# Every second tile of two expert tables as plain float32 in an eight-core encoder block on Trainium2

### Which function is being tuned?

```
def peer_ffn(x, w_q, sub_keys, u_emb, v_emb):
    q = (xb @ w_q).reshape(128, 8 heads, 2, 128)
    s = einsum('thpd,hpnd->thpn', q, sub_keys)
    sv, si = top_k(s, 16)
    cv, ci = top_k(all 16 x 16 sums of sv[0], sv[1], 16)
    e = i1 * 128 + i2                       # 16384 experts
    gate = softmax(cv)
    act = gelu(einsum('thkd,td->thk', u_emb[e], xb))
    return einsum('thk,thkd->td', gate * act, v_emb[e])
```

### What was edited?

Even units are still split, all of them by ScalarE and VectorE. Odd units of both tables are multiplied as they were loaded, as plain float32, with `h2T` (U) or `W` (V) as the other operand. GpSimd makes no low parts; it keeps `gate_early` and what it does before the tables. ScalarE makes a high part for even units alone. There are four high buffers, each for a split unit, so the high part is still made up to 8 units ahead. `h2T` has to live as long as U, so the slot on its place (176.125) moves from the slots that come in after the gates (now 4) to those that come in after U (now 4), and `rT` moves to the place of the fifth high buffer.

```diff
-GATE_SLOTS = 5
-H2_SLOTS = 3
-HIGHS = 5
-AHEAD = HIGHS + 3
+GATE_SLOTS = 4
+H2_SLOTS = 4
+HIGHS = 4
+AHEAD = 2 * HIGHS
...
-        slot_kb = [64 + 4 * i for i in range(11)] + [180.125, 168.125, 172.125] + [160.125, 164.125, 176.125, 152, 156] + [128, 132, 148]
+        slot_kb = [64 + 4 * i for i in range(11)] + [180.125, 168.125, 172.125] + [160.125, 164.125, 152, 156] + [176.125, 128, 132, 148]
...
-        rT = at("rT", [P, 3, P], O + 176.125)
+        rT = at("rT", [P, 3, P], O + 124)
...
+        def is_split(n):
+            return n % 2 == 0
+
+        def splits_to(n):
+            return sum(is_split(i) for i in range(n + 1))
+
+        split_units = [n for n in range(UNITS) if is_split(n)]
+
         def high_of(n):
-            return high_part[:, n % HIGHS]
-
-        def on_vector(n):
-            return n % 2 == 0
+            return high_part[:, (splits_to(n) - 1) % HIGHS]
...
-            for n in range(UNITS):
-                if not on_vector(n):
-                    part_low(n)
-                j = n - AHEAD - 4 * (EARLY - 1)
-                if 0 <= j < G_STEPS:
-                    gate_early(j)
+            for j in range(G_STEPS):
+                gate_early(j)
...
             def part_ready(n):
-                if on_vector(n):
-                    pe.wait_ge(low_dve, sum(on_vector(i) for i in range(n + 1)))
+                if is_split(n):
+                    pe.wait_ge(part_low, splits_to(n))
                 else:
-                    pe.wait_ge(low_pool, sum(not on_vector(i) for i in range(n + 1)))
+                    pe.wait_ge(slot_in[slot[n]], 16 * loads[n])
...
-                        mm = exact3(ps[:, bank, :], h2hi[:, k], h2lo[:, k], high_of(n)[:, i], low_of(n)[:, i],
-                                    k == 0, k == DC - 1)
+                        if is_split(n):
+                            mm = exact3(ps[:, bank, :], h2hi[:, k], h2lo[:, k], high_of(n)[:, i], low_of(n)[:, i],
+                                        k == 0, k == DC - 1)
+                        else:
+                            mm = pe.matmul(ps[:, bank, :], h2T[:, k], raw_of(n)[:, i], start=(k == 0), stop=(k == DC - 1))
...
-                    mm = exact3(ps[:, 2 + half, :], wthi[:, g % 3, i2 % 4], wtlo[:, g % 3, i2 % 4],
-                                high_of(n)[:, half], low_of(n)[:, half], i2 == 0, i2 == NK - 1)
+                    if is_split(n):
+                        mm = exact3(ps[:, 2 + half, :], wthi[:, g % 3, i2 % 4], wtlo[:, g % 3, i2 % 4],
+                                    high_of(n)[:, half], low_of(n)[:, half], i2 == 0, i2 == NK - 1)
+                    else:
+                        mm = pe.matmul(ps[:, 2 + half, :], W[:, i2], raw_of(n)[:, half], start=(i2 == 0), stop=(i2 == NK - 1))
...
             def high(n):
+                if not is_split(n):
+                    return
                 act.wait_ge(slot_in[slot[n]], 16 * loads[n])
-                if n >= HIGHS:
-                    act.wait_ge(slot_used, n - HIGHS + 1)
+                if splits_to(n) > HIGHS:
+                    act.wait_ge(slot_used, split_units[splits_to(n) - 1 - HIGHS] + 1)
...
-            for n in range(HIGHS):
+            for n in range(AHEAD - 2):
                 high(n)
...
-            for n in range(HIGHS, AHEAD):
+            for n in range(AHEAD - 2, AHEAD):
                 high(n)
```

More of the change, by code:

```diff
@@ L298, in block_kernel @@
         q_mm, q_copied, s_mm, s_copied = sem("q_mm"), sem("q_copied"), sem("s_mm"), sem("s_copied")
-        part_high, low_dve, low_pool, slot_used = sem("part_high"), sem("low_dve"), sem("low_pool"), sem("slot_used")
+        part_high, part_low, slot_used = sem("part_high"), sem("part_low"), sem("slot_used")
         gelu_done, at_mm, at_copied, w_done = sem("gelu_done"), sem("at_mm"), sem("at_copied"), sem("w_done")
@@ L532, in _ @@
                         mod_diag(s // 2 - 1)
-            def part_low(n):
-                pool.wait_ge(part_high, n + 1)
-                pool.tensor_tensor(low_of(n), raw_of(n), high_of(n).bitcast(F32), ALU.subtract).then_inc(low_pool, 1)
             def gate_early(j):
@@ L1563, in lows @@
                 for _ in range(n):
-                    while not on_vector(done[0]):
+                    while not is_split(done[0]):
                         done[0] += 1
                     i = done[0]
-                    dve.wait_ge(part_high, i + 1)
-                    dve.tensor_tensor(low_of(i), raw_of(i), high_of(i).bitcast(F32), ALU.subtract).then_inc(low_dve, 1)
+                    dve.wait_ge(part_high, splits_to(i))
+                    dve.tensor_tensor(low_of(i), raw_of(i), high_of(i).bitcast(F32), ALU.subtract).then_inc(part_low, 1)
                     done[0] += 1
@@ L1572, in lows_to @@
                 while done[0] < unit:
-                    if on_vector(done[0]):
+                    if is_split(done[0]):
                         lows(1)
```

### Where does the old version spend its time?

The page is one execution under the profiler, slowest core; times in us unless marked ns, Lnnn a source line. Parts: engine busy times, 40 slices in busy tenths (PEclk is TensorE's granted clock), DMA queues, the critical chain, the costliest instruction groups (busy, mean ns, idle before and its releaser), DMA issues.

```text
span 1057.6 us, 12024 instructions; the slowest of 8 cores (1040.6 to 1057.6 us)
## 1 busy us (share of the span) xinstructions
PE 880.7 (83%) x4489; PEld 692.0 (65%) x4489; DVE 790.7 (75%) x964; ACT 527.8 (50%) x813; POOL 544.2 (51%) x256
## 2 busy tenths in 40 slices
PE   6099999988989799879978786778898888878884
PEld 2086878567989698359756565666776565555563
DVE  2997855059658623213999999999798999959996
ACT  4145013845534332233856665555675666546663
POOL 0250000089086180002977656565797878758883
PEclk9599999999989989889989899888898999989998
DMA  8920258012526430993978684444699999999980
GB/s 265 320 89 1 100 197 300 1 63 80 180 61 160 119 146 14 287 355 120 328 248 272 209 271 156 124 147 132 196 310 314 303 268 253 239 230 288 307 273 21
DMA packets 62958, 204.85 MB, mean 194 GB/s; under 512 B 5298, under 2 KB 10034, under 8 KB 61748
## 3 DMA queue, kind: packets, MB, share of 16 engines
q1 hardware_dynamic: 62900, 204.08, 62.6%
HBM read 203.53 MB, written 0.52 MB: 193 GB/s over the span
## 4 chain that ended last, share of the span: by engine, by line
DVE 52%; PE 32%; DMA 8%; ACT 4%; POOL 2%; issue 1%; SPq 1%; DVEq 0%; ACTq 0%
DVE low_part L1568 21%; PE ps L661 10%; DVE hot L1659 8%; DVE wtlo L1677 6%; DMA raw<-in_v 5%; PE ps L667 3%; PE ps L561 3%; PE ps L562 3%; PE ps L563 3%; PE ps L873 3%; DMA ada<-in_adaT 2%; DVE hot L1655 2%; PE ps L828 1%; PE ps L859 1%; DMA XH<-in_adaT 1%
## 5 line engine op out<-in xcount | busy, mean ns | idle before, releaser
L535 POOL TENSOR_TENSOR low_part<-raw,high_part 128x1024 fp32r<-128x1024 f32 x128 | 371.4, 2911 | 185.1 <-ACT high_part L1210 185.0
L1210 ACT ACTIVATE high_part<-raw 128x1024 fp32r<-128x1024 f32 x256 | 270.3, 1061 | 149.5 <-PE ps L563 104.9
L1568 DVE TENSOR_TENSOR low_part<-raw,high_part 128x1024 fp32r<-128x1024 f32 x128 | 269.8, 2130 | 34.3 <-ACT high_part L1210 34.3
L561 PE MATMUL ps<-high_part,wthi 128*128 128x512 f32 x256 | 108.9, 425 | 44.1 <-DVE low_part L1568 39.2
L561 PE MATMUL ps<-high_part,h2hi 128*128 128x512 f32 x256 | 113.9, 445 | 21.9 <-DVE low_part L1568 20.1
L563 PE MATMUL ps<-high_part,h2lo 128*128 128x512 f32 x256 | 106.5, 416 | 0.0
L562 PE MATMUL ps<-low_part,h2hi 128*128 128x512 f32 x256 | 106.3, 415 | 0.0
L562 PE MATMUL ps<-low_part,wthi 128*128 128x512 f32 x256 | 102.7, 401 | 0.0
L563 PE MATMUL ps<-high_part,wtlo 128*128 128x512 f32 x256 | 102.5, 401 | 0.0
L561 PEld LDWEIGHTS ps<-high_part,wthi 128*128 128x128 f32 x256 | 49.4, 193 | 78.0 <-issue 41.7
L1677 DVE TENSOR_TENSOR wtlo<-W,wthi 128x512 fp32r<-128x512 f32 x32 | 85.0, 2659 | 2.1 <-ACT wthi L1244 2.1
(11 more groups left out here) (301 smaller groups left out, 1687.5 us busy)
## 6 DMA issues: line engine op xcount, KB each, us to landing
raw<-in_u SPq DMA_DIRECT2D x128, 512.0 KB, 5.8
raw<-in_v SPq DMA_DIRECT2D x128, 512.0 KB, 21.5
XH<-in_adaT SPq DMA_DIRECT2D x32, 512.0 KB, 5.4
wg<-in_w_own SPq DMA_DIRECT2D x4, 2048.0 KB, 9.6
wq<-in_w_q SPq DMA_DIRECT2D x2, 4096.0 KB, 36.0
ada<-in_adaT SPq DMA_DIRECT2D x3, 2048.0 KB, 22.1
XH<-in_xT SPq DMA_DIRECT2D x2, 2048.0 KB, 14.5
wraw<-in_w_kv SPq DMA_DIRECT2D x4, 1024.0 KB, 17.3
```

Source lines behind the costliest of these rows:

```text
L535: pool.tensor_tensor(low_of(n), raw_of(n), high_of(n).bitcast(F32), ALU.subtract).then_inc(low_pool, 1)
L561: pe.matmul(o, wh, xh, start=start, stop=False)
L1210: act.activation(high_of(n).rearrange("p a n -> p (a n)"), raw_of(n).rearrange("p a n -> p (a n)"), ACT.Copy).then_inc(part_high, 1)
L1568: dve.tensor_tensor(low_of(i), raw_of(i), high_of(i).bitcast(F32), ALU.subtract).then_inc(low_dve, 1)
```

### What were the times without the change?

| | |
|---|---|
| median of 3 runs | 1051.3 us (1050.42 to 1051.74) |
| the profiled execution: spans of its eight cores | 1040.6 to 1057.6 us |
| the core shown (3, the slowest), its time | 1057.6 us |
| busy share of TensorE matmul, VectorE, ScalarE, GpSimd | 83%, 75%, 50%, 51% |
| U loads and V loads, from issue to landing, median | 5.8 us and 21.5 us |
| moved by DMA, this core | 204.85 MB |

### What happened to the run time?

Run time went down by 4.9%.

The changed kernel takes 1004.1 us (median of four runs; 1051.5 for the kernel before, four runs). The ratio of the two is 0.951, with an interval of 0.946 to 0.956, so 51 us of 1051.5 are gone and the time on this footing is about 1000 us. One of the four executions, of 1045.4 us, ran with one die at a clock of 0.85 to 0.87 and is not in the ratio. The forecast was 987 us, the range 962 to 1024.

The account below looks back on a forecast made before the run. GpSimd's work blocking VectorE was taken as the bound. Changes of -17, -33 and +1 us, then V loads setting the end, gave 992.9 against 1057.6 (-64.7); off the 1051.3 median, 987 us, range 962 to 1024.

Parts of the forecast that it names:

- What bounds the kernel: Whole kernel: largely GpSimd's work standing in VectorE's way, making low parts of 1.20 us at best take up to 3.44.
- The price of the products: TensorE: plain tile 1.72 us against 1.38 split, 0.34 more each, adding 128 x 0.34 = 43.5 us.
- stage 3: U groups 24 to 31: plain tiles add 5.4 us, a 4.2 us wait before V goes; +1 us.
- the V loop: Products of the V table: loads at 269 GB/s take 249.5 us and set the end, last product at 981.7.
- Stage 1: U groups 0 to 15: TensorE becomes the bound, 106.8 us plus 5 of stalls; -17 us, bounds -22 and -5.
- The gate groups: U groups 16 to 23: 2.8 us a tile, 89.6 us for 32 tiles; -33 us, bounds -40 and -19.
- the 3.28 us: Gate groups: four scaled compares took 4.31 us beside GpSimd, 1.03 without; the difference read as GpSimd's 2.37 + 0.91.
- The price of 3.25 a tile: Gate groups: what VectorE needs per tile, in us, if every GpSimd gate product blocks it through the shared port lock.
- The 1061 us: Whole run if V loads came at the skill's 207 GB/s, taking 324 us; set aside for the trace's 269.
- rival (a): V loads don't bind, coming at 297 GB/s or more; TensorE ends at 958, kernel 963 us; chance 0.22.
- the 975 to 1005: Total time in us if the forecast itself holds; chance 0.57.
- Rival (c): Slower: denser TensorE work brings a granted clock of 0.81 to all stages; 1061 us; chance 0.05.

Follow-up runs that it names:

- The idle subtractions: Changed kernel plus one GpSimd subtraction of 128x1024 per odd unit, result unused and nobody waiting for it: 1061.8 us, 1.011 of the kernel before.
- the V rows together: Changed kernel with the V table stored so that the 128 rows of a V unit follow one another: 984.4 us, 0.940 of the kernel before.
- the version with gaps: Kernel with V units stored contiguously and more units split, plus short TensorE waits within the query products: 987.7 us, 0.933 of the kernel before.
- The 15 us pause: Changed kernel with TensorE held still some 15 us between the query products and U: 1014.8 us, 0.969 of the kernel before.

### Why was the prediction right, and where it was wrong?

**What bounds the kernel: right.** GpSimd's instructions stood in VectorE's way. The idle subtractions brought 1061.8 us and every long case back.

**The price of the products: right at full clock.** A plain tile was put at 1.72 us from the earlier trace rows and takes 1.72 in stage 3. The split tile's 1.38 held too: where TensorE is full throughout, with the V rows together, the V loop takes 199.3 us for 64 pairs, 3.11 us a pair, against 1.38 + 1.72 = 3.10.

**Stage 1: this is the step that failed.** Forecast -17 us, measured -3.3 (-2.2 by the prediction's own cut, 126.9 us for the 112 of the forecast), below the end of -5 that I gave. The step took TensorE's 106.8 us at full clock plus 5 us of stalls. There were no stalls to speak of (124.84 of 125 us busy); the clock was 0.81 on all eight cores. At that clock a plain tile takes 2.10 instead of 1.72 us, and a split one six times 0.263 instead of 0.23, so 64 tiles take 118 us and not 99. The same stage takes 108.7 us on the cores that had 1.00, a gain of 23: the clock costs 20 us of it, and the 106.8 at full clock were right. I had the row that showed it and priced 0.81 for all stages together, with a chance of 0.05, and never for the one stage in which a core had it. That was the mistake: stage 1 at 0.81 alone is worth 20 us and was, as all later executions show, the likely case. In those profiled in this study 4 to 8 cores of each changed version have it, and the time is that of the slowest core. In the kernel before two cores had it and their stage 1 was no longer for it (127.0 us against 131.8), as VectorE was the bound: the fall was there and cost nothing until the change made TensorE the bound.

**The gate groups: the sum came out, with two sizes off in opposite ways.** Forecast 89.6 us and -33; measured 88.8 by the same cut, and -32.9 in the table. VectorE is the bound there (84 of 84 us), as forecast. But its undisturbed work was put at 4.7 us for two tiles, from durations that overlap. From start to start it's 1.14 for the low part, twice 0.60 for the wide compares and twice 1.03 for the scaled ones, 4.40 in all. And one gate product of two was to hold VectorE, for 0.9 us; each holds it, for 0.6 to 0.7. 4.40 + 2 x 0.62 = 5.64, or 2.82 a tile, beside the forecast's 2.8: the closeness is partly luck. The reading of the earlier trace rows has the same flaw, as VectorE's timeline of the kernel before shows:

```profile
679.32 0.96 DVE L1659 TENSOR_SCALAR hot<-iota,rT 128x128 f32<-128x128 f32 x1
```

This compare runs beside the end of the product of 1.69 and takes 0.96, not 0.34. So that product was not free, and the 3.28 us are 0.62, 2.07 and 0.59 beside three GpSimd instructions, not 2.37 + 0.91 of two. What it was to show, that GpSimd's instructions make VectorE's long, stands. The lock rule of the Trainium skill ("SBUF — State Buffer", section "SBUF: two separate sides") is seen in both directions at 681 to 691 us: gate products of 1.33 to 2.33 us that waited, and compare sets of 1.63 to 2.34 that did. The price of 3.25 a tile did not come, as a product holds VectorE for 0.6 to 0.7 us and not for 0.9.

**Stage 3: right.** +1 forecast, -0.4 measured, at full clock. The wait of 4.2 us ahead of V went.

**The V loop: right that the loads set its end, the rate too low.** I took 269 GB/s from a stretch of 180 us. Over the whole time of its V loads the kernel before had moved more:

```profile
773.00:1030.00 257.00, 215.31 (x865) 158.15 (x864) 241.49 (x111) 160.75 (x173) 201.00 (x70) 0.97 0.97 279
```

279 was there to be read, and the changed kernel came to 292. The share was 0.97 to 0.99 in each case, and with the rows together it is 1.00 at 333; a busy DMA engine had not shown a ceiling. The forecast's sum for the end can be laid beside what happened on core 0. The first V load was to be issued at 728.2 and was at 742.6 (+14.4: its slot's U tile is 16 us late, as is the end of the gate groups, 717.0 for 701.0). The loads were to take 249.5 us and took 242.4 (-7.1). The last product was to follow 4 us behind and did so by 8.1 (+4.1). 14.4 - 7.1 + 4.1 = 11.4, and 981.7 + 11.4 = 993.1 is the measured end of the last matmul. The 1061 us that the prediction worked out from 207 GB/s did not come: 287 to 302 were moved. On core 3 rival (a) is what happened: V loop 201.2 us, TensorE idle for 0.9 of them.

**The sum.** By stages, -17 - 33 + 1 - 15.7 were forecast, and +2.0 (U begins later) - 3.3 - 32.9 - 0.4 - 18.7 came. Stage 1's miss of 13.7 us and the 2 us of later start passed on to the end through the start of the V loads; the faster loads gave some of it back. So the time lies within the range, and near the end of the 975 to 1005, partly because one error was set against another. Rival (c) was right of one stage and wrong of the other three, which ran at 0.96 to 1.00.

**What was not tried.** Taking the gate products from GpSimd as well: they lengthen VectorE's compares by 18.8 us. But TensorE is busy 76.22 of 84 us there, so at most some 8 of the 88.8 us can go, less what another engine would need for the products. This is an estimate, from the rows of the changed kernel alone.

### What carries over to other kernels?

Compare an instruction's shortest with its longest case before you call its engine the bound; if the long cases lie on another engine's instructions, removing that work can be worth more than it costs in products. When an edit makes TensorE the bound of a stage, price that stage at the granted clock that any core of the trace shows there, for a lower clock costs nothing as long as another engine binds. A DMA share near 1.00 isn't a ceiling of the rate: take the rate over all of a table's loads, and try what rows laid together give.

### What did the runs show of the hardware?

**The clock of 0.81.** It begins at 459 to 477 us, as the query products run ahead of U, in code that only the version with gaps touches, and ends at 623 to 635 us. (Cores 0 and 1 of the changed kernel had it once before, from 433 to 456.) It comes in pairs of cores (0 and 1, 2 and 3, and so on): one pair of the kernel before, all four of the changed one, two of the one with gaps. In the stages after, TensorE is busy 54 of 54 us in stage 3 and 139.67 of 140 in the V loop, on cores at 1.00. The 15 us pause did not end it on the four cores that had it, and the gaps of 1.4 us did not keep it away. What makes a pair have it in one execution and not in the next stays open. The Trainium skill, in "TensorE: Matmul & The Clock Gate", Part 1, puts a clock of 13/16 on a whole die for as long as dense matmuls last on three of its cores. The value agrees; pairs of one die that differ (the version with the pause, cores 0 and 2) and an end at 623 to 635 under a full TensorE do not, and the runs decide here.

**Half clock after a dry spell.** In the V loop of core 0 TensorE is idle for 4.4 us up to 863.8 and for 2.9 us up to 919.9, waiting for a low part. The granted clock is at 0.50 in the two stretches shown, which begin within or at the end of these waits, and at 1.00 between them:

```profile
862.00:868.00 6.00, 4.16 (x8) 2.83 (x9) 3.51 (x4) 3.07 (x4) 0.00 (x0) 0.50 0.89 285
...
920.00:923.00 3.00, 3.00 (x7) 2.31 (x8) 1.83 (x2) 1.57 (x2) 0.00 (x0) 0.50 1.04 345
```

So the mean of 820 to 960 is 0.96, where core 3, with no wait above 0.5 us, has 1.00. Late loads cost the wait and some half clock behind it.

**float32r and the clock.** Going from 1.00 to 0.81 makes a plain product slower by 0.38 us in 1.72 a tile, 22%, which is about what the clock takes away. A float32r one goes from 0.230 to 0.263, 14%; by the clock alone it would be 0.284. What else sets it at full clock was not looked into.
